# Attention with the values of two steps behind two rounds of scores and turning, and a fourth buffer pair for turned probabilities

### What does this kernel compute?

```python
# a: sparse attention, 4 key/value heads; of the admissible keys the best 128 by an index score
logits = where(selected, q @ k.T * 64**-0.5, -inf);  o = softmax(logits) @ v;  h = h + o @ w_o
# b: causal attention with a decay, 16 key/value heads
logits = where(causal, q @ k.T * 64**-0.5 + cum_q - cum_k, -inf);  o = softmax(logits) @ v
# c: full attention, 4 key/value heads, q and k normalised and rotated
p = softmax(q @ k.T * 64**-0.5);  o = p @ v
```

### What was edited?

TensorE's list takes two rounds together: scores and turning of round n, scores and turning of round n + 1, and then the values of both. For the values of two steps to wait in their buffers, `TURNED` has four pairs of buffers instead of three, and the copies wait for the values of the step four back rather than three back. The lists of VectorE, ScalarE, GpSimd and SyncE keep their instructions and their order.

```diff
-        TA = [sb(f"TA{i}", [P, 2, S], F32, region) for i in range(3)]
+        TA = [sb(f"TA{i}", [P, 2, S], F32, region) for i in range(4)]
...
-                                      TURNED[a][n % 3][:, :, at:at + 64], start=(j == 0), stop=(j == blocks - 1))
+                                      TURNED[a][n % 4][:, :, at:at + 64], start=(j == 0), stop=(j == blocks - 1))
...
             def steps(first, to=len(STEPS) + SUM):
-                for n in range(first, to):
-                    if n < len(STEPS):
-                        scores(n)
-                    if TURN <= n < len(STEPS) + TURN:
-                        turn(n - TURN)
-                    if n >= SUM:
-                        values(n - SUM)
+                for n in range(first, to, 2):
+                    pair = range(n, min(n + 2, to))
+                    for k in pair:
+                        if k < len(STEPS):
+                            scores(k)
+                        if TURN <= k < len(STEPS) + TURN:
+                            turn(k - TURN)
+                    for k in pair:
+                        if k >= SUM:
+                            values(k - SUM)
...
-                            if r >= 6:
-                                act_until.wait_ge(pv_done, 32 * ATT[a] + r // 2 - 2)
-                            act.activation(by_heads(TURNED[a][r // 2 % 3][:, h, :], w), by_heads(bank[4 + h][:], w), ACT_F.Copy).then_inc(tr_act, 1)
+                            if r >= 8:
+                                act_until.wait_ge(pv_done, 32 * ATT[a] + r // 2 - 3)
+                            act.activation(by_heads(TURNED[a][r // 2 % 4][:, h, :], w), by_heads(bank[4 + h][:], w), ACT_F.Copy).then_inc(tr_act, 1)
```

More of the change, by code:

```diff
@@ L222, in body @@
         PBB = [sb(f"PBB{i}", [P, S], F32, region) for i in range(ROWS)]
-        TB = [sb(f"TB{i}", [P, 2, S], F32, region) for i in range(3)]
+        TB = [sb(f"TB{i}", [P, 2, S], F32, region) for i in range(4)]
         LF, FT = sb("LF", [P, 4, NT * 16], F32, region), sb("FT", [16, S], F32, region)
@@ L231, in body @@
         PC = [sb(f"PC{i}", [P, S], F32, region) for i in range(ROWS)]
-        TC = [sb(f"TC{i}", [P, 2, S], F32, region) for i in range(3)]
+        TC = [sb(f"TC{i}", [P, 2, S], F32, region) for i in range(4)]
         rope_b = sb("rope_b", [P, 2, S], F32, region)
@@ L1535, in attend @@
                     dve_until.wait_ge(tr_full, base + r + 1)
-                    if r >= 6:
-                        dve_until.wait_ge(pv_done, 32 * ATT[a] + r // 2 - 2)
-                    dve.tensor_copy(by_heads(TURNED[a][r // 2 % 3][:, 0, :], w), by_heads(bank[4][:], w)).then_inc(tr_dve, 1)
+                    if r >= 8:
+                        dve_until.wait_ge(pv_done, 32 * ATT[a] + r // 2 - 3)
+                    dve.tensor_copy(by_heads(TURNED[a][r // 2 % 4][:, 0, :], w), by_heads(bank[4][:], w)).then_inc(tr_dve, 1)
                 if 1 <= n < len(STEPS) + 1:
```

### What did one profiled run look like?

The page is one execution under the profiler, slowest core; times in us unless marked ns, Lnnn a source line. Parts: engine busy times, 40 slices in busy tenths (PEclk is TensorE's granted clock), DMA queues, the critical chain, the costliest instruction groups (busy, mean ns, idle before and its releaser), DMA issues.

```text
span 2560.6 us, 34168 instructions
## 1 busy us (share of the span) xinstructions
PE 2525.1 (99%) x13842; PEld 2075.8 (81%) x13842; DVE 1339.1 (52%) x2305; ACT 986.9 (39%) x1685; POOL 1243.5 (49%) x609
## 2 busy tenths in 40 slices
PE   8999999999999999999999999999999999999999
PEld 5668888888777888888877888888888888888887
DVE  4884999943225699983875522124245223532121
ACT  4475423223357432233476433223233223432231
POOL 5875444444456454443686344443444344444442
PEclk9999999999999999999999999999999999999999
DMA  4111655632320455642401333223322222333321
GB/s 144 56 34 52 204 197 181 210 103 71 108 70 18 138 193 196 197 148 84 143 22 34 99 99 95 91 98 121 127 87 83 93 88 82 99 99 99 99 95 70
DMA packets 261040, 277.12 MB, mean 108 GB/s; under 512 B 7316, under 2 KB 249620, under 8 KB 260628
## 3 DMA queue, kind: packets, MB, share of 16 engines
q1 hardware_dynamic: 259284, 272.32, 32.8%
q10 hardware_dynamic: 1600, 2.62, 0.3%
HBM read 270.21 MB, written 2.10 MB: 106 GB/s over the span
## 4 chain that ended last, share of the span: by engine, by line
PE 95%; DVE 2%; ACT 1%; POOL 1%; issue 0%; DMA 0%; SPq 0%; ACTq 0%; DVEq 0%
PE bank L532 24%; PE bank L534 24%; PE bank L533 24%; PE bank L667 3%; PE bank L712 2%; PE bank L626 2%; PE bank L628 2%; PE bank L627 2%; PE bank L695 2%; PE bank L551 1%; PE bank L491 1%; PE bank L934 1%; PE bank L552 1%; PE bank L553 1%; PE bank L482 1%; PE bank L483 1%
## 5 line engine op out<-in xcount | busy, mean ns | idle before, releaser
L1904 POOL TENSOR_TENSOR wlo<-raw,whi 128x1024 fp32r<-128x1024 f32 (+1 forms) x408 | 995.8, 2461 | 1203.3 <-ACT whi L990 1110.3
L990 ACT ACTIVATE whi<-raw 128x1024 fp32r<-128x1024 f32 (+1 forms) x408 | 405.6, 1041 | 564.3 <-PE bank L534 488.8
L532 PE MATMUL bank<-Xhi,whi 128*128 128x512 f32 (+1 forms) x1568 | 617.2, 394 | 0.0
L533 PE MATMUL bank<-Xlo,whi 128*128 128x512 f32 (+1 forms) x1568 | 610.5, 389 | 0.0
L534 PE MATMUL bank<-Xhi,wlo 128*128 128x512 f32 (+1 forms) x1568 | 610.4, 389 | 0.0
L532 PE MATMUL bank<-Hhi,whi 128*128 128x512 f32 x976 | 379.9, 389 | 0.0
L534 PE MATMUL bank<-Hhi,wlo 128*128 128x512 f32 x976 | 379.7, 389 | 0.0
L533 PE MATMUL bank<-Hlo,whi 128*128 128x512 f32 x976 | 379.7, 389 | 0.0
L532 PEld LDWEIGHTS bank<-Xhi,whi 128*128 128x128 f32 (+1 forms) x1568 | 293.3, 187 | 68.5 <-issue 6.6
L534 PEld LDWEIGHTS bank<-Xhi,wlo 128*128 128x128 f32 (+1 forms) x1568 | 293.2, 187 | 63.1
L533 PEld LDWEIGHTS bank<-Xlo,whi 128*128 128x128 f32 (+1 forms) x1568 | 293.4, 187 | 62.3 <-issue 1.7
(11 more groups left out here) (303 smaller groups left out, 3371.7 us busy)
## 6 DMA issues: line engine op xcount, KB each, us to landing
ada<-in_ada_w SPq DMA_DIRECT2D x48, 1024.0 KB, 5.1
raw<-in_w_up SPq DMA_DIRECT2D x32, 1024.0 KB, 5.6
raw<-in_w_down SPq DMA_DIRECT2D x32, 1024.0 KB, 5.0
raw<-in_mlp_w_in SPq DMA_DIRECT2D x32, 1024.0 KB, 5.3
raw<-in_mlp_w_out SPq DMA_DIRECT2D x32, 1024.0 KB, 5.0
raw<-in_gmlp_w_in SPq DMA_DIRECT2D x24, 1024.0 KB, 5.0
raw<-in_gmlp_w_out SPq DMA_DIRECT2D x12, 1024.0 KB, 5.1
raw<-in_w_in_a SPq DMA_DIRECT2D x8, 1024.0 KB, 5.2
```

Of the source, the lines that this page charges most:

```text
L532: pe.matmul(b[0:rows, :], whi[s][:, c, j:j + rows], hi[:, c, :], start=(c == 0), stop=False)
L533: pe.matmul(b[0:rows, :], whi[s][:, c, j:j + rows], lo[:, c, :], start=False, stop=False)
L990: act.activation(whi[u % 2][:, c0:c1, 0:k], src[:, c0:c1, 0:k], ACT_F.Copy).then_inc(hi_done, 1)
L1904: pool.tensor_tensor(wlo[u % 2][:, c0:c1, 0:k], src[:, c0:c1, 0:k], whi[u % 2][:, c0:c1, 0:k].bitcast(F32), ALU.subtract).then_inc(lo_done, 1)
```

### How fast was the old version?

| | |
|---|---|
| median of 3 runs | 2563.0 us (2561.79 to 2563.46) |
| the profiled execution | 2562.14 us |
| its span, first to last instruction | 2560.6 us |
| TensorE busy | 2525.1 us (99% of the span) |
| VectorE, ScalarE, GpSimd busy | 1339.1, 986.9, 1243.5 us (52%, 39%, 49%) |

### Faster or slower?

The kernel now needs 0.80% more time.

The changed kernel takes 2582.92 us (median of 4 runs, 2577.21 to 2583.27); the kernel before took 2562.39 us beside it (4 runs, 2559.06 to 2563.46). The ratio is 1.0080, with a 95% interval of 1.0068 to 1.0092: 20.5 us slower, where 14.4 was forecast. The profiled span grew from 2560.6 to 2581.5 us.

The account below looks back on a forecast made before the run. The attentions were taken as bound by TensorE with little slack behind it. Losses of 8.6 us in c, 3.3 in a and 2.5 in b sum to 14.4, so 2577 us from 2563.0, with an 8-in-10 range of 2567 to 2584.

Parts of the forecast that it names:

- a sign of being wrong: Forecast wrong if VectorE's copies precede the reads, a c pair is under 5.14 us, or the clock falls inside the stages.
- the main reading: All three attentions lose, 14.4 us in sum, giving 2577 us; own range 2572 to 2582, chance 0.68.
- What TensorE saves: TensorE, each pair of steps: fewer changes between turning, values and scores save 0.28 us together.
- third part: TensorE, scores behind a turning: record group 1.08 us long instead of 1.13, 0.05 us saved.
- The odd turning in c: c: a pair's second turning waits for VectorE's copy, 2.38 us behind the first; pair 5.82 us against 5.14, 7.5 us in all.
- Attention a: Four rounds take 8.19 us, 0.53 more, five times, 2.7 us; with the end 3.3 us more.
- Attention b: Four rounds take 8.35 us, 0.38 more, five times, with 0.6 at the end; 2.5 us more.
- The ends: After step 30's scores: c worked out at 1.1 us more; a and b taken as half, 0.6 us each.
- the clock as a rival: TensorE at 1.2 GHz in 3.41-us stretches, each costing at most 1.7 us; five per attention give 2600; chance 0.06.
- the smaller case of that rival: Clock rival with one half-clock stretch in each attention: 2582 us.
- the savings reach the span: Rival, faster: even copies in c done within 1.42 us, a and b gain too; 2550 us, chance 0.07.
- only c loses: Rival, slower but less: turning 1 needs no wait, a and b keep their time; 2572 us, chance 0.13.

Follow-up runs that it names:

- the exchanged engines: Changed kernel, but ScalarE copies both banks of an even turning, and VectorE copies bank 4 and ScalarE bank 5 of an odd one; 2576.48 us.
- the values between the turnings: Changed kernel, but the values of both steps stand between the even turning and the second scores; 2571.06 us.
- the copy put first: Changed kernel, but VectorE's copy of bank 4 in even rounds stands ahead of the score reads, in all three attentions; 2583.69 us.
- the copy first and `Xhi` and `Xlo` out of the way: Pairs in c alone while scores last, VectorE's copy first, high and low parts moved; 2561.38 us against 2562.13 for the kernel before, ratio 0.9998.

### Where the prediction was right, and where it was off

The sign, the place of every stop in the middles of the attentions and the copies that end these stops were as forecast. The ends of a and b were not: there TensorE ran partly at half clock, for which the sum had no term, and which the prediction itself had named as a sign of being wrong. The time, 2583, came out 6 us above the forecast 2577: inside the range of 2567 to 2584, but just above the 2572 to 2582 that the main reading gave itself. The attentions lost 21.3 us where 14.4 had been forecast. Of the 6.9 between, some 2.5 are waits that were sized too small, 3.1 the half clock at the two ends, and 1.3 the beginnings.

- *What TensorE saves.* Turning to scores takes 0.50 us (0.51 forecast), two values 1.90 (1.89). The saving is real, and it is lost in the stop behind it. Its third part, 0.05 us for scores behind a turning, no run shows, as in c the next turning had to wait in all of them. The Trainium skill, "TensorEngine Tiling", section "Tiling Modes", says that a change of tiling mode drains the TensorE; the joints of this case, 0.08 and 0.15 us, fit that, but no run changes the mode alone.
- *The odd turning in c.* Even to odd turning 2.38 us, as forecast, ended by VectorE's copy. The pair is 5.885 instead of 5.82, as the turning that has waited takes 0.65 instead of 0.59: 8.1 instead of 7.5 us for 11 pairs. That the copy's engine decides was shown by the exchanged engines and by the values between the turnings, which each bring the distance to 1.92; that the reads ahead of the copy make it late, by the copy put first, in those pairs where nothing else stood in the way.
- *Attention a.* Scores 2 to turning 3 took 2.61 (2.62 forecast), turning 3 to turning 1 3.62 (3.50), turning 1 to values 0.40 (0.39), the values 1.68 (1.68). ScalarE's part was right to a hundredth: its first copy 0.72 us behind turning 3, its copy for block 0 another 2.38 us later. The mis-sized term is what follows: from the end of that copy (184.28) to turning 1 it took 0.25 us, where 0.14 had been taken over from VectorE's copies. The rows show 0.26 for the kernel before, whose copy ends at 182.64 and whose turning 1 starts at 182.90, and 3.62 us from turning 3 to turning 1 there too. So this distance did not change at all; what a period loses is the values of block 2, which now stand behind turning 1 (1.68 us to the next scores, where 1.03 stood). Over five periods 3.2 instead of 2.7.
- *Attention b.* Scores 2 to turning 3 took 2.78, as forecast; the distance taken over from a, 3.50, was 3.62 in the periods looked at and 3.78 in the first, so a period took 8.47 us instead of 8.35 (the first 8.63). 2.7 instead of 1.9.
- *The ends.* This is the term that failed most. "For its end I take half of c's, 0.6 us" was a guess for a and b; they lost 2.35 and 2.2. (The end of c, which was worked out, lost 1.5 for 1.1: its last odd turnings stand 1.63 us behind the even ones instead of 1.52.) For a and b some 0.7 us are the waits, near the 0.6, by luck as nothing was worked out; the other 1.5 to 1.6 is the clock: in both, the 28 value products took 3.18 us to the next turning where they take 1.68 at full clock, and in a the turning ahead of them 0.1 more. The forecast had the clock as a rival, one stretch for each attention at up to 1.7 us, and set it aside because the windows of a and b showed 1.00 with TensorE stopping in every period. In the attentions the changed kernel's profile has five stretches at half clock, that of the kernel before two: the ends of a and b and the beginning of a were added, near the smaller case of that rival, 2582. The middles with their new stops stayed at 1.00. Whether the ends fall in every execution is not shown: one of the four runs of the changed kernel took 2577.21 us at a mean granted clock of 0.998, the others 2582.85 us or more at 0.996, and by these rounded figures it had some three stretches of 3.4 us fewer (estimate). It was not profiled.
- *The rivals.* That the savings reach the span needed copies within 1.42 us of the even turning; even with the copy first and `Xhi` and `Xlo` out of the way the odd turning came 1.58 to 1.63 us behind the even one, so this rival was out of reach of any order of the lists tried here. That only c loses is refuted by the stops in a and b. The fourth buffer costs nothing. That the clock is the cause and the waits are incidental is refuted by the middles, where 14.0 of the 21.3 us were lost with no stretch at half clock.

What stays open: why the ends of a and b and the beginnings of the attentions fall to half clock in some executions and not in others; and what pairs cost or gain at the beginning of c, where the clock hides it.

### What carries over to other kernels?

When two products that share a pair of banks are moved closer together on TensorE, look for the copies that empty these banks, in the lists of the engines that make them, and count everything that stands ahead of each copy; what the move saves counts only if the cover that is left is longer than that. The Trainium skill, "Perfetto Trace Analysis", section "Optimizing Tensor Performance", wants independent groups of matmuls in rotating banks, so that the emptying of one runs under the next; here all turnings share one pair, and the order of the list was the only rotation, 2.57 us of cover against the 2.35 needed. A move in one engine's list pays only when the whole loop through the other engines has been followed: a copy put first pushed back reads, exponentials, `Xhi` and `Xlo`, and came back as a later copy.

### What did the runs show of the hardware?

- Stops of 0.8 us on TensorE in each 5.9-us pair of c, and of 0.4 and 0.85 us in each 8.3-us period of a, left the granted clock at 1.00 over 66 and 42 us. At the end of a in the changed kernel, behind a wait of 1.33 us that followed one of 0.43, it fell to 0.50, 1.2 GHz, for 3.4 us. At the end of a in the run with the copy first, waits of 1.33 and 1.19 us ahead of the same two turnings left it at 1.00. So the length of the waits alone does not tell whether it falls.
- Each of the two stretches at the ends of the changed kernel lasted 3.4 us and cost the 28 value products under it 1.5 us.
- At the beginnings of a, b and c such stretches come and go between runs whose lists are the same there; with one, c took 1.1 us more to its step 8.
